# Two transformer blocks: the second branch's first value projection split into two token halves around retention's last transposes

## The diff under test

The 8 units of the projection are put into the weight stream twice. Its four first token tiles are projected from the first copy, between the transposes into banks 0 to 3 and those into banks 4 to 7; the four last from the second copy, where the whole projection stood. The number of matmuls, of columns and of evictions stays.

```diff
@@ weight_units
-    for k in range(KT):
-        unit(rows(w1, k, C1["vf"], 256), rows(w1, k, C1["f"], 8))
+    for half in range(2):
+        for k in range(KT):
+            unit(rows(w1, k, C1["vf"], 256), rows(w1, k, C1["f"], 8))
@@
-U_A, U_FOX, U_MERGE, U_OUT, U_UP, U_DOWN, U_LAT, U_MLA, U_DIL = 24, 28, 48, 16, 92, 44, 16, len(AHEAD) + 7, 80
+U_A, U_FOX, U_MERGE, U_OUT, U_UP, U_DOWN, U_LAT, U_MLA, U_DIL = 24, 36, 48, 16, 92, 44, 16, len(AHEAD) + 7, 80
@@ Retention
-            def pe(self, pe, u0):
+            def pe(self, pe, u0, between):
+
...
                 for half in range(2):
                     if half:
+                        between(pe)
                         a.wait(pe, f"o{NT - 1}")
                     for t in range(4 * half, 4 * half + 4):
                         v.wait(pe, f"rm{t}.{RH - 1}")
@@ Fox
+            def values(self, pe, u0, half):
+
+                gemm_tokens(pe, [[(k, 0)] for k in range(KT)], 264, u0 + 8 * half, lambda t: ret.v.wait(pe, f"ot{t // 4}.{t % 4}"),
+                            self.p, [f"gv{t}" for t in range(NT)], tiles=range(4 * half, 4 * half + 4))
+
             def pe_first(self, pe, u0):
-                gemm_tokens(pe, [[(k, 0)] for k in range(KT)], 264, u0, lambda t: ret.v.wait(pe, f"ot{t // 4}.{t % 4}"), self.p, [f"gv{t}" for t in range(NT)])
+                self.values(pe, u0 - 8, 1)
                 pe.wait_ge(self.causal_set, 1)
@@ the program of TensorE
-            ret.pe(pe, u["ret"])
-            fox.pe(pe, u["fox"])
+            ret.pe(pe, u["ret"], lambda pe: fox.values(pe, u["fox"], 0))
+            fox.pe(pe, u["fox"] + 8)
```

## What the kernel has to compute

```python
h = rmsnorm(x, g_mix[l])
z = h @ w_in[l]
q_r, k_r, v_r, gt_r, q_f, k_f, v_f, f_f, a_r, a_f = split_cols(z)
...
o_r = retention_chunkwise(q_r, k_r, v_r)
mu = jnp.mean(o_r, axis=-1, keepdims=True)
var = jnp.mean(jnp.square(o_r - mu), axis=-1, keepdims=True)
o_r = ((o_r - mu) * lax.rsqrt(var + EPS)).reshape(B, S, RET_V) * g_ret_norm[l].astype(jnp.float32)
o_r = (jax.nn.silu(gt_r.astype(jnp.float32)) * o_r).astype(x.dtype)
y_r = o_r @ w_ret_o[l]

q_f = rmsnorm(q_f.reshape(B, S, FOX_HEADS, FOX_DH), g_fox_q[l])
k_f = rmsnorm(k_f.reshape(B, S, FOX_HEADS, FOX_DH), g_fox_k[l])
v_f = v_f.reshape(B, S, FOX_HEADS, FOX_DH)
log_f = jax.nn.log_sigmoid(f_f.astype(jnp.float32) + b_forget[l].astype(jnp.float32))
o_f = forgetting_attention(q_f, k_f, v_f, log_f).reshape(B, S, FOX_W).astype(x.dtype)
```

## Baseline

| what | us or share |
|---|---|
| time, median of 3 runs | 3121.23 (3117.0 to 3124.27) |
| the profiled execution, its time | 3123.93 |
| its span in the trace | 3122.1 |
| TensorE matmul busy | 3001.0 (96%) |
| GpSimd busy (the splits) | 1125.4 (36%) |
| VectorE busy | 1278.1 (41%) |
| ScalarE busy | 938.1 (30%) |
| mean granted TensorE clock | 0.988 |

### Its profile

The page is one execution under the profiler, slowest core; times in us unless marked ns, Lnnn a source line. Parts: engine busy times, 40 slices in busy tenths (PEclk is TensorE's granted clock), DMA queues, the critical chain, the costliest instruction groups (busy, mean ns, idle before and its releaser), DMA issues.

```text
span 3122.1 us, 39088 instructions
## 1 busy us (share of the span) xinstructions
PE 3001.0 (96%) x14522; PEld 2396.7 (77%) x14522; DVE 1278.1 (41%) x1641; ACT 938.1 (30%) x1546; POOL 1125.4 (36%) x885
## 2 busy tenths in 40 slices
PE   7999998999999999999999999999999999999998
PEld 6778776788777888888887766668788888878876
DVE  2573656311331000002435578860456565661132
ACT  3232555300121000001123356651444444530011
POOL 2424110344445444444445710004434343444443
PEclk9999999999999999999999999999999999999999
DMA  3111000211322111113113300012422323241132
GB/s 129 38 55 45 20 29 14 95 47 47 108 68 84 47 47 47 47 47 101 47 47 114 95 31 14 18 36 73 120 62 78 79 75 84 65 161 47 47 108 85
DMA packets 102914, 202.91 MB, mean 65 GB/s; under 512 B 14608, under 2 KB 27664, under 8 KB 102288
## 3 DMA queue, kind: packets, MB, share of 16 engines
q1 hardware_dynamic: 65808, 123.53, 13.9%
q10 hardware_dynamic: 36992, 77.77, 7.4%
HBM read 157.22 MB, written 31.46 MB: 60 GB/s over the span
## 4 chain that ended last, share of the span: by engine, by line
PE 79%; DVE 11%; ACT 5%; issue 2%; POOL 1%; DMA 1%; ACTq 0%; POOLq 0%; SPq 0%; DVEq 0%
PE ps L348 32%; PE ps L364 13%; PE ps L309 11%; PE ps L1851 8%; PE ps L1054 2%; PE ps L2055 1%; PE ps L1085 1%; DVE mla_ptl L1018 1%; ACT ps L994 1%; DVE mla_nm L1027 1%; PE ps L1070 1%; PE ps L1714 1%; PE ps L1072 1%; PE ps L1071 1%; PE ps L1376 1%
## 5 line engine op out<-in xcount | busy, mean ns | idle before, releaser
L3050 POOL TENSOR_TENSOR wh<-raw,zeros 128x512 fp32r<-128x512 f32 x440 | 484.4, 1101 | 1940.3 <-PE ps L348 616.5
L3052 POOL TENSOR_TENSOR wl<-raw,wh 128x512 fp32r<-128x512 f32 x440 | 640.7, 1456 | 34.5
L348 PE MATMUL ps<-hth,wh 128*128 128x512 f32 x1168 | 462.2, 396 | 0.4 <-issue 0.3
L348 PE MATMUL ps<-hth,wl 128*128 128x512 f32 x1168 | 461.8, 395 | 0.0
L348 PE MATMUL ps<-htl,wh 128*128 128x512 f32 x1168 | 461.8, 395 | 0.0
L364 PE MATMUL ps<-hth,wh 128*128 128x512 f32 x704 | 286.9, 408 | 2.1 <-DVE fox_vl L1267 2.1
L364 PE MATMUL ps<-hth,wl 128*128 128x512 f32 x704 | 280.9, 399 | 0.0
L364 PE MATMUL ps<-htl,wh 128*128 128x512 f32 x704 | 280.9, 399 | 0.0
L348 PEld LDWEIGHTS ps<-hth,wh 128*128 128x128 f32 x1168 | 219.3, 188 | 55.3 <-DVE dil_ot L2745 0.7
L348 PEld LDWEIGHTS ps<-hth,wl 128*128 128x128 f32 x1168 | 219.3, 188 | 53.6
L348 PEld LDWEIGHTS ps<-htl,wh 128*128 128x128 f32 x1168 | 219.2, 188 | 53.6
(11 more groups left out here) (427 smaller groups left out, 5630.9 us busy)
## 6 DMA issues: line engine op xcount, KB each, us to landing
raw<-in_stream_dram SPq DMA_DIRECT2D x440, 256.0 KB, 2.6
dil_stg<-dil_stg ACTq DMA_DIRECT2D x96, 128.0 KB, 2.4
dil_sz<-vd_dram ACTq DMA_DIRECT2D x12, 512.0 KB, 4.2
heads_raw<-heads_dram ACTq DMA_DIRECT2D x8, 512.0 KB, 7.5
norm_x<-in_x_dram ACTq DMA_DIRECT2D x1, 4096.0 KB, 16.3
x_dram<-norm_x ACTq DMA_DIRECT2D x8, 512.0 KB, 3.2
down_x<-x_dram ACTq DMA_DIRECT2D x1, 4096.0 KB, 12.5
x_dram<-down_x ACTq DMA_DIRECT2D x8, 512.0 KB, 3.0
```

What stands on the lines that cost most here:

```text
L348: ins = nc.tensor.matmul(ps[:, bank + half, :], w[:, j % 2, c:c + P], a[:, k, HALF * half:HALF * half + HALF], start=first and q == 0, sto ...
L3050: nc.gpsimd.tensor_tensor(wh[:, s, :], raw[:, s, :], zeros[:].to_broadcast([P, HALF]), ALU.add).then_inc(w_hi, 1)
L3052: nc.gpsimd.tensor_tensor(wl[:, s, :], raw[:, s, :], wh[:, s, :], ALU.subtract).then_inc(w_split, 1)
```

## Expected

TensorE and the weight pipe were taken to share the limit; 220.5 + 22.5 + 3.5 + 22.5 = 269 against 247.6, plus 21.4 and about 0.5 for a DMA wait, gave 3143 us, 3138 to 3148.

## Measured

New time over old: 1.0077, so slower.

| | before | changed |
|---|---|---|
| time, median of four runs (range) | 3122.73 us (3117.0 to 3124.27) | 3145.85 us (3145.19 to 3147.63) |
| ratio, 95% interval | | 1.0077 (1.0065 to 1.0089) |
| the profiled execution, its time and span | 3123.93, 3122.1 | 3146.1, 3144.3 |
| TensorE matmul busy | 3001.0 | 3001.7 |
| GpSimd busy | 1125.4 | 1145.5 |

The change costs 23 us, 0.77%. All of it lies in one stage, which grew by 51.92 - 28.05 = 23.87 us. Before that stage the changed run was 1.13 us ahead, and what follows took the same time within 0.6 us; so the spans differ by 22.2. TensorE's busy time did not grow: it waits.

What follows compares the result with a forecast made beforehand.

Steps and rivals of the forecast that it cites:

- main cause: Value projection: a doubled unit feeds 12 matmuls, 1.47 us, but the next split starts only once the current unit has begun.
- The first half's matmuls still start near 220.5 us, so that moving them buys nothing.: Value projection's first half: it needs banks whose gating VectorE starts only at 219.56, behind the last normalization.
- Split follows split after 3.0 us.: Weight pipe in the halved projection: 3.0 us per unit, from the latents' 3.52 without excess DMA wait; each half about 22.5.
- Transposes and first gating between the halves take about 3.5 us.: Between the projection's halves: 16 transposes and the second half's first gating add about 3.5 us, an estimate.
- About 0.5 us for a DMA wait.: Allowance of about 0.5 us for a DMA wait, on top of the plus 21.4 us for the projection.
- Nothing behind the projection has slack to give the loss back.: After the value projection: no later work recovers the lost time, since everything next reads these banks.
- 21.4: Added time up to ScalarE's read of the forget column: stage end at 269 against 247.6, before the DMA wait.

## Looking back

### Why the prediction was right in its direction and main cause, and which term it mis-sized

The change made the kernel 23 us slower, 3145.85 against 3122.73 us (ratio 1.0077, 1.0065 to 1.0089); the forecast was 3143, 3138 to 3148.

**The main cause.** The weights come as units of 128x512, which GpSimd must split in two before TensorE can use them. In the changed kernel most of the 16 units take 2.91 us of split and hand-over, and the 12 matmuls that a unit feeds are only 1.47 us of work. Before, each of 8 units fed 24 matmuls, which filled 2.93 us. With the units doubled and the order left as it was, the kernel took 3146.4 us, as slow as the whole change. With the order changed and the units not doubled (each used for two row blocks, the weights of the odd ones left out) it took 3128.7 us. With the change kept and only the used 264 of 512 columns split, it took 3136.86 us, 9.0 less than the change. So the pipe of the units is the cause. In it GpSimd's split is the first limit: 1.04 + 1.26 us for 512 columns, while TensorE waits 1.20 us at most units. With the split shortened, waits for the loads come next, 6.8 us of GpSimd's time in four waits; the 13.8 us of the loss that are left then were not divided further.

**The first half's matmuls still start near 220.5 us, so that moving them buys nothing.** Held. They started 0.90 us after VectorE's first gating, as before (0.91), and TensorE stood 8.53 us until then, since VectorE gates only behind the last normalization. With the order changed alone, the kernel even took 5.6 us more than before.

**Split follows split after 3.0 us.** Held: 2.91 us. The figure was read in the projection of the second block's latents, another stage that works in halves, and served here. Each half was to take 22.5 us; the first took 22.3.

**Transposes and first gating between the halves take about 3.5 us.** Too much: 2.5 us, 1.91 for the 16 transposes and 0.61 of waiting. The 3.5 does not follow from its two rows, 4 transposes in 1.11 us and 8 gatings in 5.36: at these prices 16 transposes and one gating are 5.1 us. The row of the transposes was at the lower clock (granted clock 0.50); here the granted clock was 1.00.

**About 0.5 us for a DMA wait.** This is the term that was mis-sized. One load of 256 KB took 6.75 us in place of 2.7, and GpSimd stood idle 4.16 us for it in place of 0.53: 3.6 us more. The load left just behind the 2 MB store of retention's heads, which ScalarE issues once the last bank is gated. In the kernel before, the same store runs beside a projection whose units have 24 matmuls; the longest load there took 4.5 us, and only 1.23 us of TensorE's idle time came of it:

```profile
233.14 1.04 POOL L3050 TENSOR_TENSOR wh<-raw,zeros 128x512 fp32r<-128x512 f32 x1 [2.00 <-DMA raw<-in_stream_dram]
...
235.58 0.39 PE L309 MATMUL ps<-wh,hth 128*128 128x264 f32 x1 [1.23 <-POOL wl L3052]
```

With the store issued in two halves TensorE's longest wait for a unit fell from 4.83 to 2.25 us and another, of 1.83, appeared beside the first half of the store: the waits go where the store goes. The time gained by that, 0.97 us, is not clear of the noise, but the stage was 2.0 us shorter in the profiled executions.

The DMA share of the changed kernel, in three stretches (us; busy time of PE, PEld, DVE, ACT and POOL; granted clock; DMA share; GB/s): in the first half, at the store, and in the wait behind it:

```profile
223.50:241.60 18.10, 11.26 (x81) 10.01 (x81) 0.00 (x0) 0.00 (x0) 14.46 (x13) 1.00 0.31 89
...
244.10:251.60 7.50, 5.82 (x36) 4.68 (x36) 1.89 (x3) 0.00 (x0) 4.62 (x4) 1.00 0.79 268
251.60:256.40 4.80, 0.06 (x1) 0.00 (x0) 1.84 (x2) 0.00 (x0) 2.27 (x2) 0.79 0.52 183
```

That the store and the loads are issued by different engines did not keep them apart: the load's time to landing rose from 2.7 to 6.75 us while the DMA share stood at 0.79. By the Trainium skill, "DMA: Bandwidth & Descriptors", section "Issuing engines are not separate DMA queues", transfers issued by different engines run on the same 16 DMA engines and interleave; this case agrees, with those numbers.

**Nothing behind the projection has slack to give the loss back.** Held: from ScalarE's read of the forget column to the end of the span it was 2873.9 us against 2874.5.

The sum was 21.4 + 0.5 = 21.9 us; the stage grew by 23.87. The terms missed by -0.2 (first half), -1.0 (between the halves) and +3.7 (second half with the late load) against 22.5, 3.5 and 22.5; the 0.5 us of the forecast covers a part of the last. That the time still came within 3 us of the forecast is in part luck, as the misses of -1.0 and +3.7 are of opposite sign. The kernel before is 1.5 us of the rest: its median was 3121.23 us over three runs when the forecast was made and 3122.73 over four now.

### What to carry to other kernels

Before work is cut into halves that read the same streamed weights twice, divide a unit's own work by two and compare it with the time from one hand-over of the pipe to the next, read from a stage of the same kernel that already works in halves: here 1.47 us against 2.91, and the difference is paid at every unit. Ask also what releases the moved work: the banks of the first half came free only behind the last normalization, so the idle time it was to fill, 8.53 us, stayed idle. A store that moves into a stage which has just lost its slack costs more there than before: 3.6 us over a unit's usual 1.20 us of waiting, where it had cost 1.23.

### What the runs showed of the hardware

TensorE's clock stayed at its upper level, 2.4 GHz (granted clock 1.00 from 223.5 to 241.6 us), although the engine stood idle for 1.20 us in every 2.91. After the waits of 8.53 and 4.83 us the next matmuls ran at the lower level, 1.2 GHz (0.50 from 219.3 to 223.5 and from 256.4 to 261.0). By the Trainium skill, "TensorE: Matmul & The Clock Gate", section "What's actually happening", the throttled state is the default and activity releases it; the trace agrees in that each stretch at 0.50 follows a wait and ends while matmuls run. At the lower level a unit's 12 matmuls took 2.58 us from the first start to the last (256.50 to 259.08) and still fitted into the loop, so a unit grew only from 2.91 to 3.12 us.

After shorter waits the runs show both levels. With the order changed and the units not doubled, the matmuls behind a wait of 2.60 us ran at the lower level (0.58 from 247.5 to 251.0). With the store in two halves, those behind a wait of 2.25 us ran at the upper one (1.00 from 254.9 to 268.0), while a wait of 1.83 us came shortly before the lower one (0.57 from 231.9 to 238.1).

The split's operations on GpSimd did not fall quite in proportion to the columns: with 264 columns in place of 512, a factor of 0.52, they took 0.63 and 0.75 us in place of 1.04 and 1.26, a factor of 0.60.
